# RWKV-7 preparation rewritten: sigmoid gates, a shifted read of the decay, the norm's root as exp of a logarithm, table sets loaded by hand

## The chip, the cores and the metric

The kernel runs as one program on 8 cores of one Trainium2 chip. Time is the device time of the slowest core, in microseconds. The runs before the change took 1128.78, 1107.14 and 1109.51 us; the median is 1109.51 us. The profile is of one further execution; it shows the slowest of its cores, core 2. The cores ended between 1075.6 and 1098.1 us, and the mean granted clock of the matrix engine was 0.89 to 0.91 on all of them.

## The reference

The reference is one decoder layer for a prompt of 2048 tokens and, with the same weights, a sample group of eight sequences with four new tokens each. One projection of the normalised input feeds three head groups: sliding-window attention, dilated attention, and RWKV-7 time mixing with six heads of 64. Their outputs go through an output projection and a squared-ReLU MLP. The change touches the third group alone, and there what is computed per token ahead of the recurrence:

```python
zs = (zc + (z_prev - zc) * w['c_mu']).astype(f32)
r, k, v, zw, za, zg = jnp.split(zs, C_SPLITS, axis=-1)
w_log = -softplus(-(w['c_w0'] + jnp.tanh(zw) @ w['c_w2'])) - 0.5
decay = jnp.exp(-jnp.exp(w_log))
a = sigmoid(w['c_a0'] + za @ w['c_a2'])
g = sigmoid(zg) @ w['c_g2']
kk = heads(k * w['c_k_k'])
kk = kk / jnp.maximum(jnp.sqrt(jnp.sum(kk * kk, axis=-1, keepdims=True)), 1e-12)
k = k * (1.0 + (a - 1.0) * w['c_k_a'])
# S_t = S_{t-1} diag(w_t) + (S_{t-1}(-kk_t)) (kk_t*a_t)^T + v_t k_t^T ;  y_t = S_t r_t
```

The log of the decay is therefore a negative constant times a sigmoid, the removal key kk is the scaled key over its norm within a head, and the learning rate a scales it again.

## The kernel before

Each core owns 256 prompt tokens and one sequence of the sample group. Four stages follow each other: the combined projection (to about 395 us on core 2), the two attentions (398 to 502 us), the RWKV block (502 to 855 us), and output projection with MLP (to the end). Since a core needs the recurrent state that precedes its own tokens, its RWKV block goes through all 2048 positions, in eight segments of 256 columns (`WSEG`); only in the last one (`full(seg)`) are outputs made. Features lie on the 128 partitions, three blocks of them (two heads each), so most tiles of a segment are 128 x 768.

**Within a segment** the recurrence is done in chunks of 64 columns. The *preparation* makes, from the shifted and mixed projection `zs`, five operands: the running sum of the log decay `cs` (a scan within each chunk, centred on the chunk's middle), its exponentials `De` (up to a column), `Dp` (up to the column before) and `Di` (inverse), the normalised key `kk`, and from these `al` (alpha = Dp * kk), `be` (beta = -a * kk * Di) and `ka` (kappa = k * Di). The Gram products `A` (beta against alpha, L2308) and `B` (kappa against alpha) follow on the matrix engine; the unit triangular matrices that come of `A` are inverted in blocks of 16 on GpSimd (L2789 to L2803), to which SyncE carries the diagonals through DRAM and back (L2819 to L2862); and the levels `Q`, `V1` to `V3`, `WU` and the state steps finish the segment.

**The order is written out by hand.** The list `PROMPT_ORDER` (L2116 to L2124) names steps with the number of segments by which each is ahead; `prompt_order()` expands it to one list of events, and each engine walks that list in program order and issues its own part (`tensor_walk`, `scalar_walk`, `vector_walk`, `pool_walk`). The preparation steps P0 to P13 stand in it two segments ahead of the finishing steps; P11 to P13 are the mixing and the tanh of the next segment. The 38 small steps of the sample group (`SampleRwkv`) are put behind preparation steps from segment 1 on. Nothing in an engine's queue is reordered at run time: a wait holds up all that stands behind it. The waits are counted semaphores, one for each engine (`V`, `S`, `E`, `G` for vector, scalar, matrix engine and GpSimd): `W_(V, "kkn", seg)` waits until vector has ended the step that carries the name `kkn` in segment `seg`.

**The preparation step by step**, with the lines that the prediction uses:

- P0, GpSimd: the shift, `zs` = previous token less this one, 1792 columns (2816 in the last segment), L2772. In GpSimd's queue it stands behind the inverse of the segment before; that inverse ends with a transposing copy.
- P13 and P1, vector: the mixing of `zs`; P13, scalar: tanh of the decay's low-rank input (L2565). The matrix engine multiplies it in P1 (L2458).
- P2, scalar: tanh of half the decay's argument (`lw`, L2573); GpSimd: `lw` * 0.5 + 0.5, a sigmoid (L2778). Scalar also scales the key into `kk` (L2590) and squares it into `tB` (L2591), block by block.
- P3, matrix engine: the argument of a (L2463). Vector: the scan (L2691), the chunk's middle, centring (L2697), and the sum without the column itself (L2699).
- P4, scalar: tanh for a (`av`), and the key's factor, of `av` with the halved parameters `hka`, `omka` (L2596).
- P5, scalar: the exponentials `emid` (L2580), `dend` (L2581), `De` (L2583, last segment alone), `Dp` (L2584), `Di` (L2586). Vector: the scaled key `kp` (L2702). Matrix engine: the sum of squares within a head (L2473).
- P6: vector clips the sum (L2705), scalar takes its square root (L2600), P7: vector the reciprocal (L2711). P8, matrix engine: the product that spreads the reciprocal to all features, `kback` (L2478).
- P9, vector: `kkn` (L2715), alpha (L2717), beta0 (L2720). P10: beta (L2724), kappa (L2726).

The root of the norm is this group:

```python
if i == 6:
    W_(V, "ssmax", seg)
    S.done(e.activation(ksum[:, :], ksum[:, :], ACT.Sqrt), "sroot", seg)
if i == 7:
    W_(S, "sroot", seg)
    V.done(e.reciprocal(ksum[:, :], ksum[:, :]), "sinv", seg)
```

After the last segment, `finish` normalises the outputs: variance, root (L2608), reciprocal (L2750). The constants of the block are loaded and made in `RwkvShared`, while the attention stage runs; its method `mix` (from L2943) is issued on vector at the end of that stage. Scalar's function tables are loaded by the compiler wherever a function of another set follows.

## Time and profile before

| | before |
| --- | --- |
| runs | 1128.78, 1107.14, 1109.51 us; median 1109.51 |
| profiled execution, its own time | 1100.2 us |
| its span (slowest core, core 2) | 1098.1 us |
| matrix engine busy | 907.8 us (83%) |
| weight loads busy (beside the products) | 830.1 us (76%) |
| vector busy | 643.2 us (59%) |
| scalar busy | 459.9 us (42%) |
| GpSimd busy | 366.4 us (33%) |
| DMA, mean | 114 GB/s |

The span is the time from the first to the last instruction of the core; the execution's own time is a little more than it. The shares of busy time are over the whole span and mix four stages with different limits, so a step is read in its own stretch of the timeline. In the views a group's line gives engine, line, operation, and the tiles as out<-in with their shapes, then busy time and the mean of one, then the idle time just before them and what ended it.

### The profile page before, as it was taken

What the parts mean: (1) busy time and instruction counts of PE and PEld (TensorE: products, weight loads), DVE (VectorE), ACT (ScalarE), POOL (GpSimd) and SP (SyncE); (2) the same over time, 40 slices, a digit from 0 to 9 for tenths busy, and PEclk for the clock granted to TensorE, in tenths of its full rate; (3) what the DMA queues carried; (4) which work ended last, traced back from release to release, by engine and by line L of the source; (5) the groups of instructions that cost most, each with busy time, mean ns of one, the idle gap of its engine ahead of it and who ended that gap; (6) DMA issues with size and microseconds to landing.
All of it is one profiled execution on the core that took longest, in us unless ns stands there. A gap on an engine that the chain in (4) does not pass through costs nothing. (4 is left out here: it accounts for less than half of the span.)

```text
span 1098.1 us, 27167 instructions; the slowest of 8 cores (1075.6 to 1098.1 us)
## 1 busy us (share of the span) xinstructions
PE 907.8 (83%) x11465; PEld 830.1 (76%) x11465; DVE 643.2 (59%) x1004; ACT 459.9 (42%) x772; POOL 366.4 (33%) x448
## 2 busy tenths in 40 slices
PE   3888999959999966776578898887867499999996
PEld 3887799859899954354467777776767399999996
DVE  3579487785875213345676763778623366664443
ACT  4656324314423215424564553665311244444331
POOL 2777267657640011121444541545230002220000
PEclk9999999969999987886587877998988799999998
DMA  9252445745666647151122111121112645555552
GB/s 281 78 171 76 169 130 129 178 117 128 133 174 129 135 128 248 56 133 47 42 57 43 32 44 20 50 69 25 26 18 91 99 134 175 186 180 182 180 174 97
DMA packets 100903, 125.27 MB, mean 114 GB/s; under 512 B 54728, under 2 KB 82572, under 8 KB 96944
## 3 DMA queue, kind: packets, MB, share of 16 engines
q1 hardware_dynamic: 100784, 123.55, 41.2%
q8 instruction: 91, 1.49, 0.6%
q14 instruction: 28, 0.23, 0.1%
HBM read 103.36 MB, written 20.16 MB: 112 GB/s over the span
## 5 line engine op out<-in xcount | busy, mean ns | idle before, releaser
L393 PE MATMUL p_bank<-p_hh,p_wh 128*128 128x342 f32 (+1 forms) x500 | 165.9, 332 | 20.7 <-DVE p_stage L789 16.5
L394 PE MATMUL p_bank<-p_hl,p_wh 128*128 128x342 f32 (+1 forms) x500 | 163.4, 327 | 0.0
L393 PEld LDWEIGHTS p_bank<-p_hh,p_wh 128*128 128x128 f32 x500 | 96.0, 192 | 26.7 <-issue 14.9
L3189 DVE TENSOR_TENSOR l_first_w_low<-l_first_w,l_wh 128x1024 fp32r<-128x1024 f32 x54 | 66.1, 1226 | 63.0 <-ACT l_wh L3138 63.0
L394 PEld LDWEIGHTS p_bank<-p_hl,p_wh 128*128 128x128 f32 x500 | 96.4, 193 | 0.0
L395 PE MATMUL p_bank<-p_hh,p_wal 128*128 128x342 f32 (+1 forms) x260 | 85.6, 329 | 0.0
L3138 ACT ACTIVATE l_wh<-l_first_w 128x1024 fp32r<-128x1024 f32 x54 | 57.0, 1057 | 66.0 <-DMA l_first_w<-w_late 59.8
L3260 POOL TENSOR_TENSOR l_u<-l_u 128x260 f32<-128x260 f32 x32 | 24.2, 757 | 162.5 <-DVE l_u L3213 162.5
L395 PE MATMUL p_bank<-p_hh,p_wsl 128*128 128x342 f32 x240 | 77.7, 324 | 0.0
L3109 PE MATMUL l_bank<-l_u_high,l_wh 128*128 128x260 f32 x256 | 73.6, 287 | 0.0
L3109 PE MATMUL l_bank<-l_h_high,l_wh 128*128 128x260 f32 x256 | 72.8, 284 | 0.6 <-DVE l_h_low L3203 0.6
L3110 PE MATMUL l_bank<-l_u_low,l_wh 128*128 128x260 f32 x256 | 72.4, 283 | 0.0
L3110 PE MATMUL l_bank<-l_h_low,l_wh 128*128 128x260 f32 x256 | 72.3, 282 | 0.0
L393 PE MATMUL p_bank<-p_wvh,p_xh 128*128 128x384 f32 (+2 forms) x136 | 50.9, 374 | 16.7 <-DVE p_xl L738 16.7
L547 POOL TENSOR_TENSOR p_squares<-p_squares 128x512 f32<-128x512 f32 (+3 forms) x34 | 45.2, 1329 | 38.9 <-ACT p_squares L586 37.5
L779 DVE TENSOR_TENSOR p_wal<-p_war,p_wh 128x1536 fp32r<-128x1536 f32 x15 | 34.5, 2303 | 39.9 <-POOL p_wsr L534 33.4
L789 DVE TENSOR_TENSOR p_stage<-p_stage,p_bank 128x342 f32<-128x342 f32 x105 | 50.1, 504 | 12.5 <-PE p_bank L395 8.7
L529 POOL TENSOR_TENSOR p_wsr<-p_war 128x512 f32<-128x512 f32 x15 | 28.0, 1869 | 87.6 <-PE p_bank L395 79.4
L3111 PE MATMUL l_bank<-l_u_high,l_first_w_low 128*128 128x260 f32 x192 | 54.2, 282 | 0.0
L3111 PE MATMUL l_bank<-l_h_high,l_first_w_low 128*128 128x260 f32 x192 | 54.1, 282 | 0.0
L2778 POOL TENSOR_SCALAR cp_lw<-cp_lw 128x768 f32<-128x768 f32 x8 | 6.7, 831 | 130.4 <-ACT cp_lw L2573 130.4
L395 PEld LDWEIGHTS p_bank<-p_hh,p_wal 128*128 128x128 f32 x260 | 49.8, 192 | 0.0
(431 smaller groups left out, 2638.5 us busy)
## 6 DMA issues: line engine op xcount, KB each, us to landing
l_first_w<-w_late SPq DMA_DIRECT2D x54, 512.0 KB, 4.6
p_war<-w_fm SPq DMA_DIRECT2D x20, 1024.0 KB, 6.9
l_wr<-w_late SPq DMA_DIRECT2D x18, 512.0 KB, 4.6
cp_z<-zseg SPq DMA_DIRECT2D x7, 899.5 KB, 4.8
p_rows<-x_chunk SPq DMA_DIRECT2D x4, 1368.0 KB, 10.4
zseg<-p_stage SPq DMA_DIRECT2D x35, 128.5 KB, 6.6
p_xr<-x_tile SPq DMA_DIRECT2D x8, 512.0 KB, 4.1
out_projT<-p_stage SPq DMA_DIRECT2D x9, 342.0 KB, 9.7
```

The source lines that it names most:

```text
L393: pe.matmul(out, wh_, mh, start=first, stop=False)
L394: pe.matmul(out, wh_, ml, start=False, stop=False)
L395: return pe.matmul(out, wl_, mh, start=False, stop=last)
L529: pool.tensor_tensor(s1, a21, a22, ALU.add).then_inc(summed, 1)
L547: pool.tensor_tensor(to[:, 0:k, 0:n], squares[:, 0:k, 0:n], squares[:, k:2 * k, 0:n], ALU.add).then_inc(folded, 1)
L779: dve.tensor_tensor(low, raw, wslot(wh[q % 2], A11, 3).bitcast(F32), ALU.subtract).then_inc(w_low, 1)
L789: dve.tensor_tensor(keep(q, to, n), keep(q, of, n), pbank(q, p, n), ALU.add).then_inc(joined, 1)
L3109: pe.matmul(out(n), w, high[:, k0 + k, :], start=(first and k == 0), stop=False)
L3110: pe.matmul(out(n), w, low[:, k0 + k, :], start=False, stop=False)
L3111: mm = pe.matmul(out(n), v, high[:, k0 + k, :], start=False, stop=(last and k == UNIT_K - 1))
L3138: act.activation(wh[u % NH][:, :, :], wr[u % NR], ACT.Copy).then_inc(w_high, 1)
L3189: dve.tensor_tensor(wl[u % NR], wr[u % NR], wh[u % NH][:, :, :].bitcast(F32), ALU.subtract).then_inc(w_low, 1)
```

## The change

The diff does the following, all in the RWKV block unless said otherwise.

- **Gates.** The three tanh gates of the prompt become the sigmoid function, with the parameter as bias instead of its half. GpSimd's two rescalings (`lw`, and `sg` in the last segment) go, and with them the halves in the factors of `kscale`, beta0 and beta; the scan waits for scalar's `lw` instead of GpSimd's.
- **Decay.** `cprev` (vector) and `Dp` (scalar) go. `De` gets a tile of its own with 65 columns for each chunk: column 0 is the exponential of the chunk's middle, columns 1 to 64 those of the centred sum. Alpha reads columns 0 to 63, `rho` (last segment) columns 1 to 64. `De` is thus made in every segment.
- **Key's scale.** The scaled copy of the key and its three squares go; scalar squares the key rows of `zs` in one pass over 768 columns. The square of the scale moves into the weights of the norm's sum (`ksumw`), the scale into those of the product that spreads it (`kback`, from a new constant that is transferred with the others); both are made in `mix`. `kkn` multiplies the key rows of `zs` itself, so the shift of the next segment gets a wait for `kkn`.
- **Norm's root.** The square root on scalar and the reciprocal on vector become a logarithm and an exponential with factor -0.5, both on scalar.
- **Tables.** A class `ActTable` remembers which set scalar holds and loads one by hand where another is needed: the square-root set at the start of the projection and of the MLP stage, the exponential set at the start of the attention stage, in the RWKV block the sigmoid set (which holds tanh) ahead of the gates, the set with exp and ln ahead of the exponentials, and the square-root set ahead of the last root and for two steps of the sample group. Each is issued ahead of the waits of what follows in the first two stages and the MLP; in the RWKV block it is issued where the function is, behind that step's waits.

```diff
+SQRT_SET, TANH_SET, EXP_SET = "sqrt_and_others", "sigmoid_and_others", "natural_log_exp_and_others"
+
+
+class ActTable:
+
+
+    def __init__(self):
+        self.held = None
+
+    def need(self, act, name):
+        if self.held != name:
+            act.preload_act_table_set(name)
+            self.held = name
...
+            ActTable().need(act, SQRT_SET)
...
+            ActTable().need(act, EXP_SET)
...
-        Dp, Di, kp, yc, y = lw, cs, tA, tA, kk
+        Di, kp, yc, y = cs, tA, tA, kk
         lift, gain = lw, av
         be_, ka_, al_ = ([big(f"{x}{i}") for i in range(2)] for x in ("be", "ka", "al"))
-        rho, bv, gg = map(big, ("rho", "bv", "gg"))
-        De = rho
+        bv, gg = map(big, ("bv", "gg"))
+        rho = lw
+        De = s.sb(n_("De"), [P, NP3 * NCH, CB + 1])
...
                     W_(S, "av", seg); W_(S, "gg", seg); W_(S, "kk2", seg)
                     for p in range(NP3):
-                        mm = e.matmul(pb[32 * p:32 * p + 32, 0, :], hsum[:, :], tB[:, p, :], start=True, stop=True)
+                        mm = e.matmul(pb[32 * p:32 * p + 32, 0, :], ksumw[:, p, :], tB[:, p, :], start=True, stop=True)
                     E.done(mm, "kksum", seg)
...
                 if i == 8:
-                    W_(V, "sinv", seg)
+                    W_(S, "sinv", seg)
                     for p in range(NP3):
-                        mm = e.matmul(pb[:, p, :], hback[:, p, :], ksum[:, :], start=True, stop=True)
+                        mm = e.matmul(pb[:, p, :], kback[:, p, :], ksum[:, :], start=True, stop=True)
                     E.done(mm, "kback", seg)
...
             def prepare(event, i, seg):
                 if i == FIRST_MIX:
                     W_(V, "mixed_w", seg); W_(E, "a_pre", seg - 1)
+                    need(e, TANH_SET)
                     S.done(e.activation(th[0:64, :], zs[0:64, 9, :], ACT.Tanh), "tanh", seg)
                     if full(seg):
-                        S.done(e.activation(sg[:, :], zs[:, 10, :], ACT.Tanh, scale=0.5), "sgate", seg)
+                        S.done(e.activation(sg[:, :], zs[:, 10, :], ACT.Sigmoid), "sgate", seg)
                 if i in (2, 4):
-                    name, src_, dst, base = {2: ("lw", "w_pre", lw, 0), 4: ("av", "a_pre", av, 3)}[i]
+                    name, src_, dst, base = {2: ("lw", "w_pre", lw, W0), 4: ("av", "a_pre", av, W0 + 3)}[i]
                     W_(E, src_, seg)
-                    W_(V, "alpha" if i == 2 else "beta0", seg - 1)
+                    W_(V, "scan" if i == 2 else "beta0", seg - 1)
+                    need(e, TANH_SET)
                     for p in range(NP3):
-                        a = e.activation(dst[:, p, :], pb[:, p, :], ACT.Tanh, scale=0.5, bias=hbias[:, base + p:base + p + 1])
+                        a = e.activation(dst[:, p, :], pb[:, p, :], ACT.Sigmoid, bias=pv(base, p))
                     S.done(a, name, seg)
                 if i == 5:
                     if full(seg):
                         W_(E, "g_pre", seg)
                         S.done(e.activation(gg[:, :, :], pb[:, :, :], ACT.Copy), "gg", seg)
-                    W_(V, "cprev", seg)
+                    W_(V, "centred", seg)
+                    need(e, EXP_SET)
                     S.done(e.activation(emid[:, :, chunks_of(seg)], cmid[:, :, :], ACT.Exp, scale=-DECAY), "emid", seg)
                     S.done(e.activation(dend[:, :, chunks_of(seg)], ends(cs[:, :, :], CB - 1), ACT.Exp, scale=-DECAY), "dend", seg)
-                    if full(seg):
-                        S.done(e.activation(De[:, :, :], cs[:, :, :], ACT.Exp, scale=-DECAY), "De", seg)
-                    S.done(e.activation(Dp[:, :, :], lw[:, :, :], ACT.Exp, scale=-DECAY), "Dp", seg)
+                    W_(V, "alpha", seg - 1)
+                    e.activation(De[:, :, 0:1], cmid[:, :, :].rearrange("p k b -> p (k b)").unsqueeze(2), ACT.Exp, scale=DECAY)
+                    S.done(e.activation(De[:, :, 1:CB + 1], by_chunk(cs[:, :, :]), ACT.Exp, scale=-DECAY), "De", seg)
                     W_(S, "dend", seg); W_(S, "De", seg)
                     S.done(e.activation(Di[:, :, :], cs[:, :, :], ACT.Exp, scale=DECAY), "Di", seg)
                 if i == 2:
-                    W_(V, "mixed", seg); W_(V, "beta0", seg - 1)
-                    for p in range(NP3):
-                        a = e.activation(kk[:, p, :], zs[:, 3 + p, :], ACT.Copy, scale=pv(KK, p))
-                        a2 = e.activation(tB[:, p, :], zs[:, 3 + p, :], ACT.Square, scale=pv(KK, p))
-                    S.done(a2, "kk2", seg)
+                    W_(V, "mixed", seg); W_(E, "kksum", seg - 1)
+                    S.done(e.activation(tB[:, :, :], zs[:, 3:6, :], ACT.Square), "kk2", seg)
                 if i == 4:
                     W_(S, "av", seg); W_(V, "kappa", seg - 1)
                     for p in range(NP3):
-                        a = e.activation(tA[:, p, :], av[:, p, :], ACT.Identity, scale=hka[:, p:p + 1], bias=omka[:, p:p + 1])
+                        a = e.activation(tA[:, p, :], av[:, p, :], ACT.Identity, scale=pv(KA, p), bias=oka[:, p:p + 1])
                     S.done(a, "kscale", seg)
                 if i == 6:
                     W_(V, "ssmax", seg)
-                    S.done(e.activation(ksum[:, :], ksum[:, :], ACT.Sqrt), "sroot", seg)
+                    need(e, EXP_SET)
+                    S.done(e.activation(ksum[:, :], ksum[:, :], ACT.Ln), "sln", seg)
+                    W_(S, "sln", seg)
+                    S.done(e.activation(ksum[:, :], ksum[:, :], ACT.Exp, scale=-0.5), "sinv", seg)
...
                     W_(E, "var", seg)
+                    need(e, SQRT_SET)
...
-                    W_(G, "lw", seg); W_(S, "Di", seg - 1); W_(V, "kappa", seg - 1); W_(S, "emid", seg - 1)
+                    W_(S, "lw", seg); W_(S, "Di", seg - 1); W_(V, "kappa", seg - 1); W_(S, "De", seg - 1)
...
-                    own("centred")
-                    V.done(e.tensor_tensor(lw[:, :, :], cs[:, :, :], lw[:, :, :], ALU.subtract), "cprev", seg)
...
-                if i == 7:
-                    W_(S, "sroot", seg)
-                    V.done(e.reciprocal(ksum[:, :], ksum[:, :]), "sinv", seg)
                 if i == 9:
                     W_(E, "kback", seg)
-                    W_(S, "kk2", seg)
-                    V.done(e.tensor_tensor(kk[:, :, :], kk[:, :, :], pb[:, :, :], ALU.mult), "kkn", seg)
+                    V.done(e.tensor_tensor(kk[:, :, :], zs[:, 3:6, :], pb[:, :, :], ALU.mult), "kkn", seg)
                     W_(S, "Di", seg); own("kkn"); W_(E, ("T", 1, 1), seg - 2)
-                    V.done(e.tensor_tensor(al[:, :, :], Dp[:, :, :], kk[:, :, :], ALU.mult), "alpha", seg)
+                    V.done(e.tensor_tensor(by_chunk(al[:, :, :]), De[:, :, 0:CB], by_chunk(kk[:, :, :]), ALU.mult), "alpha", seg)
                     if full(seg):
-                        V.done(e.tensor_tensor(rho[:, :, :], De[:, :, :], zs[:, 0:3, :], ALU.mult), "rho", seg)
-                    V.done(e.scalar_tensor_tensor(out=be[:, :, :], in0=av[:, :, :], scalar=1.0, in1=kk[:, :, :],
-                                                  op0=ALU.add, op1=ALU.mult), "beta0", seg)
+                        V.done(e.tensor_tensor(by_chunk(rho[:, :, :]), De[:, :, 1:CB + 1], by_chunk(zs[:, 0:3, :]), ALU.mult), "rho", seg)
+                    V.done(e.tensor_tensor(be[:, :, :], av[:, :, :], kk[:, :, :], ALU.mult), "beta0", seg)
                 if i == 10:
                     own("beta0")
-                    V.done(e.scalar_tensor_tensor(out=be[:, :, :], in0=be[:, :, :], scalar=-0.5, in1=Di[:, :, :],
+                    V.done(e.scalar_tensor_tensor(out=be[:, :, :], in0=be[:, :, :], scalar=-1.0, in1=Di[:, :, :],
                                                   op0=ALU.mult, op1=ALU.mult), "beta", seg)
                     V.done(e.tensor_tensor(ka[:, :, :], kp[:, :, :], Di[:, :, :], ALU.mult), "kappa", seg)
...
-                    W_(E, ("T", 2, 1), seg - 1)
+                    W_(E, ("T", 2, 1), seg - 1); W_(V, "kkn", seg - 1)
                     G.done(e.tensor_tensor(zs[:, zb, :], z[:, zb, 0, 0:W], z[:, zb, 0, 1:W + 1], ALU.subtract), "shift", seg)
-                if i == 1 and full(seg):
-                    W_(S, "sgate", seg)
-                    G.done(e.tensor_scalar(sg[:, :], sg[:, :], 0.5, 0.5, ALU.mult, ALU.add), "sgate", seg)
-                if i == 2:
-                    W_(S, "lw", seg)
-                    G.done(e.tensor_scalar(lw[:, :, :], lw[:, :, :], 0.5, 0.5, ALU.mult, ALU.add), "lw", seg)
...
-                       (self.idt[:, :], cst["ident"])]
+                       (self.idt[:, :], cst["ident"]), (self.kback[:, :, :], cst["krow"])]
...
+        dve.tensor_scalar(self.oka[:, :], par[:, KA:KA + 3], -1.0, 1.0, ALU.mult, ALU.add)
+        dve.tensor_tensor(self.kback[:, :, :], self.kback[:, :, :], self.hback[:, :, :], ALU.mult)
+        for p in range(NP3):
+            dve.tensor_scalar(self.ksumw[:, p, :], self.hsum[:, :], par[:, KK + p:KK + p + 1], par[:, KK + p:KK + p + 1],
+                              ALU.mult, ALU.mult)
         for p in range(NP3):
             dve.tensor_scalar(self.rko[:, p, :], self.hones[:, :], par[:, RK + p:RK + p + 1], None, ALU.mult)
...
+    give("cst_krow", np.broadcast_to(I["c_k_k"][0].reshape(1, NP3, P), (96, NP3, P)))
```

## Rows read from the trace of the kernel before

**Rows 1.** Busy time by stretch, RWKV stage: window, us, PE, PEld, DVE, ACT, POOL, clock, DMA, GB/s
```profile
502.00:855.00 353.00, 275.27 (x6928) 237.96 (x6928) 215.67 (x388) 167.97 (x375) 127.43 (x264) 0.82 0.19 43
```

**Rows 2.** The matrix engine's waits, 502 to 855 us: us in total, times, longest
```profile
PE cp_ring L2308 <- DVE cp_be L2724: 14.2, 4, 5.4
...
PE cp_pb L2478 <- DVE cp_ksum L2711: 10.8, 7, 4.2
```

**Rows 3.** Groups of instructions, 502 to 855 us
```profile
L2711 DVE RECIPROCAL cp_ksum<-cp_ksum 96x256 f32<-96x256 f32 x8 | 14.0, 1744 | 3.4 <-ACT cp_ksum L2600 3.4
...
L2699 DVE TENSOR_TENSOR cp_lw<-cp_cs,cp_lw 128x768 f32<-128x768 f32 x8 | 8.6, 1075 | 0.3
...
L2591 ACT ACTIVATE cp_tB<-cp_zs,rw_par 128x256 f32<-128x256 f32 x24 | 12.4, 517 | 0.0
...
L2600 ACT ACT_TABLE_LOAD x8 | 10.3, 1283 | 0.1
...
L2778 POOL TENSOR_SCALAR cp_lw<-cp_lw 128x768 f32<-128x768 f32 x8 | 6.7, 831 | 130.4 <-ACT cp_lw L2573 130.4
```

**Rows 4.** Timeline, segment 0: start us, us, engine, line, tiles, [idle before <-releaser]
```profile
512.64 0.20 ACT L2580 ACTIVATE cp_emid<-cp_cmid 128x12 f32<-128x12 f32 x1
...
513.59 0.82 ACT L2586 ACTIVATE cp_cs<-cp_cs 128x768 f32<-128x768 f32 x1
514.43 1.28 ACT L2600 ACT_TABLE_LOAD   x1
516.17 1.75 DVE L2711 RECIPROCAL cp_ksum<-cp_ksum 96x256 f32<-96x256 f32 x1 [0.56 <-ACT cp_ksum L2600]
...
517.98 2.93 PE L2478 MATMUL cp_pb<-cp_ksum,rw_hback 96*128 96x256 f32 x6 [4.24 <-DVE cp_ksum L2711]
...
514.05 3.17 POOL L2772 TENSOR_TENSOR cp_zs<-cp_z 128x1792 f32<-128x1792 f32 x1 [6.15 <-PE cp_ring L2324]
...
524.97 1.56 PE L2308 MATMUL cp_ring<-cp_al,cp_be 64*64 64x64 f32 x48 [4.07 <-DVE cp_be L2724]
```

**Rows 5.** Timeline of vector and GpSimd, segment 6, with an update of segment 5
```profile
707.62 0.21 POOL L2800 TENSOR_TENSOR l_mix<-l_mix,cp_tmp 96x14 f32<-96x14 f32 x1
...
741.69 0.96 DVE L2717 TENSOR_TENSOR cp_al<-cp_lw,cp_kk 128x768 f32<-128x768 f32 x1
...
741.84 0.89 POOL L2800 TENSOR_TENSOR l_mix<-l_mix,cp_tmp 96x14 f32<-96x14 f32 x1
...
743.58 6.09 DVE L2724 SCALAR_TENSOR_TENSOR cp_be<-cp_be,cp_cs 128x768 f32<-128x768 f32 x1
...
743.98 4.88 POOL L2772 TENSOR_TENSOR cp_zs<-cp_z 128x2816 f32<-128x2816 f32 x1
```

**Rows 6.** Timeline of vector, segment 1
```profile
550.87 2.68 DVE L2717 TENSOR_TENSOR cp_al<-cp_lw,cp_kk 128x768 f32<-128x768 f32 x1
```

**Rows 7.** Timeline, segment 5
```profile
708.82 3.23 DVE L2088 TENSOR_SCALAR cs_yc<-cs_yc,rw_par 128x4 f32<-128x4 f32 x3
...
708.81 1.56 PE L2478 MATMUL cp_pb<-cp_ksum,rw_hback 96*128 96x256 f32 x6 [1.13 <-DVE cp_ksum L2711]
...
716.33 0.93 PE L2308 MATMUL cp_ring<-cp_al,cp_be 64*64 64x64 f32 x48 [1.42 <-DVE cp_be L2724]
```

**Rows 8.** Timelines outside the segments: projection, attention, the tail, the last stage
```profile
9.30 1.28 ACT L566 ACT_TABLE_LOAD   x1 [9.30 <-DMA p_wvr<-w_v]
...
404.93 1.28 ACT L1534 ACT_TABLE_LOAD   x1 [11.54 <-DVE p_nb L1616]
...
494.73 0.67 DVE L2950 TENSOR_SCALAR rw_rko<-rw_hones,rw_par 128x128 f32<-128x128 f32 x3
...
498.09 0.61 DVE L1638 TENSOR_TENSOR p_mo<-p_o,p_rsb 128x256 f32<-128x256 f32 x1
...
848.35 0.47 ACT L2608 ACTIVATE cp_ksum<-cp_pb,rw_cc 96x256 f32<-96x256 f32 x1 [0.74 <-PE cp_pb L2496]
...
874.55 0.43 DVE L3197 TENSOR_TENSOR l_x<-l_x,l_bank 128x260 f32<-128x260 f32 x1 [12.60 <-DMA l_ones<-cst_ones]
```

24 lines of the change are left out of this document (19 added, 5 removed).

## The prediction

> **What bounds the kernel now.** I read the stretches first. The RWKV stage, which holds nearly all of the change, runs from 502 to 855 us; in it the matrix engine is busy for 275 of 353 us, vector for 216, scalar for 168 and GpSimd for 127 [rows 1]. So no engine is full, and what counts is what the matrix engine waits for. The list of waits says it: of 78 us without matmuls, 14.2 us lie before the first Gram product of a segment (L2308), waiting for beta (L2724), in four of the eight segments; 10.8 us lie before the product that spreads the key norm (L2478), waiting for its reciprocal (L2711), in seven [rows 2]. Both ends belong to the preparation that is rewritten. The reader should see in the group list what one instruction of that preparation costs [rows 3], and then in three timelines when it is on the path: segment 0 [rows 4], segment 6, read with segment 1 [rows 5, 6], and segment 5 [rows 7]. The last group holds the places outside the segments where the change adds or takes something [rows 8]. (I number segments 0 to 7 and use the core that the profile shows.)
>
> **The change part by part.** The sum is made against the profiled execution, 1100.2 us (its span is 1098.1). The median of the runs shown is 9.3 us above it, and the predicted time is that median plus the sum.
>
> Vector work removed: per segment the reciprocal (1.74 us) and the subtraction for the previous column (1.08 us) [rows 3]. GpSimd loses the rescaling of the decay, 0.83 us [rows 3]; in the inverse that follows in its queue the next thing awaited is a transfer, so I cost this at nothing. Scalar loses six short passes for the key (three of them at L2591, 0.52 us each [rows 3]) for one square over 768 columns at about the 0.82 us of another pass of that width [rows 4]. In segment 0 and later this stands before the matmul for a, whose result scalar has to await anyway: nothing on the path. The alpha and beta0 forms keep their 768 columns; the one-column shift changes only their address pattern. I take the 0.96 us of alpha [rows 5] for both.
>
> Norm root. Now: Di ends at 514.41, the square-root table is loaded from 514.43 to 515.71, and the reciprocal runs from 516.17 to 517.92 [rows 4]; so root and hand-over take 0.46 us, and the result comes 3.5 us after Di. After: the table (now for exp and ln) is loaded ahead of emid, Di ends 1.28 later and 0.2 later again for the extra column of De (a 12-column pass takes 0.20 [rows 4]) and one more wait of scalar for itself, about 0.1; then Ln and Exp, each at 0.46. That is 1.58 + 0.92 = 2.5 after the old end of Di: **1.0 us** earlier. The matrix engine waited 4.24 us there [rows 4], so all of it counts in segments 0 and 1 (equal waits: 10.8 less 1.1 in segment 5 [rows 7] leaves 9.7, two of 4.24 and four of 0.3). In the other segments the gain is the small wait: four times 0.3, **-1.2 us**.
>
> The shift on GpSimd (L2772) is the step that is moved. It gets a new wait, for kkn of the segment before, because kkn now reads the key rows of zs itself. Behind it in GpSimd's queue stands only the inverse, which awaits the diagonal transfers of the next Gram product; SP's next load of z awaits the mixing after the shift, one segment ahead. Who pays is vector: in segment 6 the shift ran from 743.98 for 4.88 us and beta, begun at 743.58, took 6.09 us [rows 5]; in segment 1 alpha took 2.68 [rows 6]. GpSimd also comes in between two vector operations: an update of 14 columns, 0.21 us alone, took 0.89 beside alpha, and was done before beta0 ended [rows 5]. So while the shift awaits kkn, it will be released just as alpha, beta0 and beta begin, and will get in before beta in every segment. Its 3.17 us [rows 4] now fall in segment 0 between 514.05 and 517.22, long before kkn, and in segment 5 they were spent on small sample operations (3.23 us for three [rows 7]) before kkn.
> - Segment 0: the matrix engine waits for beta (4.07 us [rows 4]), so the stall counts: +3.17. The first tanh now needs its own table, +1.28, since attention leaves the exp-and-ln set. With the root's 1.0: **+3.4 us**.
> - Segment 1: alpha's stall grows from 1.72 to 3.17, the root gives 1.0: **+0.4 us**.
> - Segment 5: root and product come 1.1 earlier and kkn 2.0 more, without the blocked sample operations; the stall adds 3.17: **+0.1 us**. The 1.42 us before L2308 [rows 7] stay.
> - Segment 6: the stall is already there (5.1 us): 0. Segments 2, 3, 4 and 7 are not among the four where the Gram product waits for beta [rows 2]: the matrix engine comes later than beta, so the stall, where new, is covered by its own work. If that cover is gone, 3.17 each in 3 and 4.
>
> The subtraction that goes (1.08 us) stands on vector ahead of the first evictions of V. Bounds 0 and 1.08 in each of segments 2 to 7; I take 0.3, as the matrix engine has other products there: **-1.8 us**.
>
> At the edges. Set-up: after it, a store's division follows on vector without idle (498.09 [rows 8]), so what is added is exposed: one product of 384 columns (half of a 768-column pass, 0.5) and three short ones (0.67 for three of 128 columns [rows 8], these have 32: 0.3), a tiny one more: **+0.9 us**. Tail: the root of the last normalisation (848.35, after an idle wait for its sums [rows 8]) now finds another set; the load follows the wait: **+1.28 us**. The two loads that end idle time at 9.30 and 404.93 [rows 8] move ahead of their waits; between 0 and -1.28 each, as later transfers may take it back: **-1.2 us** for both. The load at the head of the last stage is hidden beside the transfers that its first addition awaits until 874.55, 12.6 us idle [rows 8].
>
> One rule speaks against by-hand loads. The rows show 1.28 us for the switch, and 0.46 from its end to the reciprocal [rows 4]. The Trainium skill (ScalarE: Activation LUTs, What ACT_TABLE_LOAD costs) counts a further drain and says 2.66 us for every switch; by that, the two loads newly on the path (first tanh, tail) would cost 2.8 us more and the sum would be +4.6 instead of +1.9. The rows decide here, since nothing of that length stands between the load and the next instruction.
>
> Sum: -1.2 + 3.4 + 0.4 + 0.1 - 1.8 + 0.9 + 1.28 - 1.2 = **+1.9 us**: 1102.0 for a profiled execution, **1111 us** for the median.
>
> **The rivals.**
> - Forecast as above, 1111, own range 1106 to 1117: 0.52.
> - *Vector keeps the port.* If alpha, beta0 and beta run through and the shift comes after kappa, segment 0 gives +0.3, segment 1 -2.7, segment 5 -1.4 (all its wait), segment 6 -5.1; with -1.2, -1.8 and the edges (+1.0) -10.9: 1099. For it: beta follows within 0.1 us. Against: the update of 14 columns. 0.23.
> - *The preparation leaves the path.* Both waits of rows 2 vanish, -25.0, plus edges and tanh load, +2.3: 1087, 2.0% faster. Against it: half of the 14.2 us is the port. 0.05.
> - *Slower: the port stall uncovered everywhere.* Place: before beta, seven segments. Price 6 x 3.17 + 4.88 = 23.9, less 6.9 paid now, plus 3.5 of set-up and two loads, and 0.63 more for each of five Gram products that start after a wait (1.56 against 0.93 us [rows 4, 7]): +23.7, 1133, with no gain kept. It decides where the matrix engine reaches the Gram product within 3 us of beta. Against: rows 2 show four segments with no such wait. 0.06.
> - *A switch costs 2.66 us* in these places: 1114; the rows hardly bear it out. 0.02.
> - *Nothing moves:* gains and stalls fall where the next wait takes them up, 1109.5. For it: 78 us of idle time are spread over many waits. 0.12.
>
> **How the numbers follow.** The likeliest is 1111. The range, 1096 to 1122: below, vector keeps the port, with 3 us for the spread of medians (1107 to 1110); above, the forecast with stalls in segments 3 and 4 uncovered (6.3), the unknown terms at their ends (-1.8 and -1.2 both at zero) and 2 us of spread. What is left out is the two far cases and the tails, about 0.15. About 2% (22 us) is what a measurement of this kernel can tell from no change. Faster by that: 0.06 (the third case and a tail); slower: 0.07; between: 0.87.
>
> **What would show it.** Right: reciprocal and subtraction gone, the product that spreads the norm without wait from segment 2 on and with some 3.2 us in 0 and 1; the shift (L2772 before) starting within 0.2 us of kkn or of the end of the inverse, and one of alpha, beta0 or beta at about 4 us in segments 0 to 6; 1.28 us of table load ahead of the last root. Wrong: alpha to kappa in 4 us while the shift waits; the first Gram product without wait; or the matrix engine's busy time itself changed, which nothing here predicts.

## The result: 1.3% slower, and the profile after

The changed kernel ran at a median of 1120.24 us against 1108.33 us of the kernel before, measured beside it; the ratio is 1.0129, interval 1.0088 to 1.017, some 14 us. The ratios, here and below, are of fast executions alone; of the kernel before that leaves out the one of 1128.78 us. The forecast was +1.9 us, and its range ended at 1122, 1.1% above the median that it started from; the ratio lies just above that. The profiled execution took 1121.3 us, its slowest core (core 7) 1119.5 us.

Single cores differ by up to 33 us from one execution to the next, much of it ahead of the RWKV block. So I compare the medians of the eight cores for stretches that can be found in every trace: from the last product of the attentions to the first of the RWKV block ("entry"), from one first Gram product to the next ("to A0" ... "to A7", A3 being that of segment 3), and on to the first product of the last stage. All numbers are microseconds.

| kernel | entry | to A0 | A1 | A2 | A3 | A4 | A5 | A6 | A7 | to last stage | whole stretch |
| --- | --- | --- | --- | --- | --- | --- | --- | --- | --- | --- | --- |
| before | 2.6 | 21.9 | 31.9 | 31.8 | 39.9 | 48.3 | 36.9 | 32.9 | 31.8 | 74.4 | 351.5 |
| after | 4.8 | 24.2 | 31.7 | 30.8 | 44.1 | 51.4 | 38.2 | 32.9 | 32.1 | 76.8 | 368.4 |

The stretch is 16.9 us longer. The matrix engine is busy in it for as long as before, 272.4 against 272.7 us as medians of the cores, and idle for 96.0 instead of 79.8 us; so what has to be explained is waiting. (The last stage behind it was 4.3 us shorter, 231.9 against 236.2 us: its first addition waited 3.5 instead of 7.8 us for its transfer. In a second execution of the changed kernel it was not shorter, 237.8 us.) The matrix engine's waits show where. The columns are the wait's place and releaser, then us in total, times and the longest, core 7, from 516 us to the first products of the last stage:

```profile
PE cp_ring L2333 <- DVE cp_be L2750: 21.5, 5, 7.0
PE cp_pb L2483 <- ACT cp_th L2595: 9.6, 3, 4.5
PE cp_pb L2503 <- ACT cp_ksum L2632: 7.5, 2, 4.3
...
PE cs_bank L1857 <- ACT cs_av L1961: 4.5, 1, 4.5
...
PE cs_bank L1905 <- ACT cs_tok L1980: 2.7, 1, 2.7
```

Against [rows 2], core 2 before, the wait for beta has grown from 14.2 to 21.5 us and from four segments to five; that for the norm's root fell from 10.8 us in seven segments to 7.5 in two. As medians of the cores the waits for beta were 4.1, 2.8, 3.0, 1.2 and 5.4 us in segments 0, 1, 2, 5 and 6 before (segment 2 had none on cores 2 and 6 alone), and are 7.0, 4.2, 2.5, 2.4 and 5.2 us now; segments 3, 4 and 7 have none in either kernel. New among the long ones is the wait for `cs_av`, the sample group's gate.

The groups that answer to [rows 3] (group, busy us and mean ns of one, idle time before it):

```profile
L2747 DVE TENSOR_TENSOR cp_be<-cp_av,cp_kk 128x768 f32<-128x768 f32 x8 | 30.8, 3844 | 0.0
...
L2798 POOL TENSOR_TENSOR cp_zs<-cp_z 128x1792 f32<-128x1792 f32 (+1 forms) x7 | 28.4, 4052 | 78.4 <-DVE cp_kk L2742 78.4
...
L109 ACT ACT_TABLE_LOAD x21 | 26.9, 1283 | 18.0 <-DVE cp_zs L2714 8.4 <-PEq L2216 5.7 <-DVE cs_ksum L2053 3.0
```

Beta0 takes 3.84 us instead of some 0.95, the shift waits for `kkn` each time, and ahead of the 21 table loads scalar stands idle for 18.0 us. Of these, 5.7 lie at the start of the last stage; in the other 12.3 scalar waits for something, and the load comes behind that wait. Ahead of the compiler's 19 loads in this part of the kernel before, eight of which are in [rows 3], it was 0.2 us.

Segment 0 of the same core, as [rows 4] (start, us, engine, line, tiles, idle before):

```profile
515.98 2.90 PE L2483 MATMUL cp_pb<-cp_th,rw_w 64*128 64x256 f32 x6 [4.49 <-ACT cp_th L2595]
...
530.16 2.93 PE L2503 MATMUL cp_pb<-cp_ksum,rw_kback 96*128 96x256 f32 x6 [3.21 <-ACT cp_ksum L2632]
...
534.18 0.96 DVE L2744 TENSOR_TENSOR cp_al<-cp_De,cp_kk 128x768 f32<-128x768 f32 x1
534.25 3.92 POOL L2798 TENSOR_TENSOR cp_zs<-cp_z 128x1792 f32<-128x1792 f32 x1 [37.14 <-DVE cp_kk L2742]
535.06 3.93 DVE L2747 TENSOR_TENSOR cp_be<-cp_av,cp_kk 128x768 f32<-128x768 f32 x1
...
540.12 1.56 PE L2333 MATMUL cp_ring<-cp_al,cp_be 64*64 64x64 f32 x48 [7.04 <-DVE cp_be L2750]
...
543.75 1.28 ACT L109 ACT_TABLE_LOAD   x1 [1.16 <-DVE cp_zs L2714]
545.05 0.42 ACT L2595 ACTIVATE cp_th<-cp_zs 64x256 f32<-64x256 f32 x1
```

The root ends the wait at 3.21 instead of 4.24 us. The shift starts 0.07 us after alpha, needs 0.75 us more than alone, and beta0 takes 3.0 us more than alone; the Gram product has waited 7.04 us. Then scalar first waits for the mixing (releaser `cp_zs`) and only then loads the tanh's table.

Segment 3 holds what the forecast did not look at:

```profile
630.11 1.28 ACT L109 ACT_TABLE_LOAD   x1
631.41 0.57 ACT L1961 ACTIVATE cs_av<-cs_bank,rw_hbias 128x4 f32<-128x4 f32 x3
632.00 1.28 ACT L109 ACT_TABLE_LOAD   x1
632.03 1.45 PE L1857 MATMUL cs_bank<-cs_sg,rw_g 128*128 128x4 f32 x6 [4.54 <-ACT cs_av L1961]
...
642.80 3.93 DVE L2747 TENSOR_TENSOR cp_be<-cp_av,cp_kk 128x768 f32<-128x768 f32 x1
...
646.65 0.15 DVE L2053 TENSOR_SCALAR cs_ksum<-cs_bank 96x4 f32<-96x4 f32 x1
646.82 1.28 ACT L109 ACT_TABLE_LOAD   x1 [2.99 <-DVE cs_ksum L2053]
...
648.73 1.44 PE L1857 MATMUL cs_bank<-cs_ksum,rw_hback 96*128 96x4 f32 x6 [4.21 <-DVE cs_ksum L2056]
```

The sample's gate for a is a tanh that now falls between two uses of the exp-and-ln set: two loads, and the matrix engine stands 4.54 us. A few microseconds later the sample's norm queues behind the stalled beta0, and its square-root table is loaded behind that wait. This load costs nothing: from the clipped sum (L2053) to the product it is 2.08 us, on all cores, as in the kernel before, since the reciprocal between them stands on vector behind beta and kappa in either case.

### The profile page after: what moved, and what is told of

Its sections match the earlier page's. It is cut to its first block and busy times, and to the rows that moved or that the text cites. A ratio compares the mean times of both kernels' runs of the same rounds, so it can differ in the third digit from the quotient of the medians.

```text
span 1119.5 us, 27124 instructions; the slowest of 8 cores (1087.5 to 1119.5 us)
## 1 busy us (share of the span) xinstructions
PE 922.8 (82%) x11465; PEld 844.8 (75%) x11465; DVE 632.0 (56%) x993; ACT 454.7 (41%) x749; POOL 359.3 (32%) x439
## 5 line engine op out<-in xcount | busy, mean ns | idle before, releaser
L408 PE MATMUL p_bank<-p_hh,p_wh 128*128 128x342 f32 (+1 forms) x500 | 168.7, 337 | 27.0 <-DVE p_stage L805 18.6
L409 PE MATMUL p_bank<-p_hl,p_wh 128*128 128x342 f32 (+1 forms) x500 | 166.3, 333 | 0.0
L408 PEld LDWEIGHTS p_bank<-p_hh,p_wh 128*128 128x128 f32 x500 | 99.0, 198 | 32.3 <-issue 17.9
L409 PEld LDWEIGHTS p_bank<-p_hl,p_wh 128*128 128x128 f32 x500 | 99.3, 199 | 0.0
L410 PE MATMUL p_bank<-p_hh,p_wal 128*128 128x342 f32 (+1 forms) x260 | 88.2, 339 | 0.0
L3288 POOL TENSOR_TENSOR l_u<-l_u 128x260 f32<-128x260 f32 x32 | 24.2, 756 | 155.6 <-DVE l_u L3241 155.6
L795 DVE TENSOR_TENSOR p_wal<-p_war,p_wh 128x1536 fp32r<-128x1536 f32 x15 | 34.5, 2303 | 36.6 <-POOL p_wsr L549 32.1
L2798 POOL TENSOR_TENSOR cp_zs<-cp_z 128x1792 f32<-128x1792 f32 (+1 forms) x7 | 28.4, 4052 | 78.4 <-DVE cp_kk L2742 78.4
L410 PEld LDWEIGHTS p_bank<-p_hh,p_wal 128*128 128x128 f32 x260 | 52.2, 201 | 0.0
## 6 DMA issues: line engine op xcount, KB each, us to landing
p_rows<-x_chunk SPq DMA_DIRECT2D x4, 1368.0 KB, 10.8
```

The source lines that it names most:

```text
L408: pe.matmul(out, wh_, mh, start=first, stop=False)
L409: pe.matmul(out, wh_, ml, start=False, stop=False)
L410: return pe.matmul(out, wl_, mh, start=False, stop=last)
L795: dve.tensor_tensor(low, raw, wslot(wh[q % 2], A11, 3).bitcast(F32), ALU.subtract).then_inc(w_low, 1)
L2798: G.done(e.tensor_tensor(zs[:, zb, :], z[:, zb, 0, 0:W], z[:, zb, 0, 1:W + 1], ALU.subtract), "shift", seg)
```

## Experiments

Two theories, and a rival. *Shift*: the wait for `kkn` puts the shift beside beta0, and that is most of it. *Loads*: the tables loaded by hand stand behind their waits and between the sample's steps. *Clock*: the kernel is merely granted less clock. Whole stretches, the matrix engine's idle time in them (both as medians of the cores of one execution), and ratios to the kernel before on the same chip, for all runs:

| run | whole stretch | idle in it | ratio to before |
| --- | --- | --- | --- |
| kernel before | 351.5 | 79.8 | 1 |
| changed kernel, first and second time | 368.4, 371.8 | 96.0, 94.5 | 1.0129, 1.0164 [1.0084, 1.0245] |
| loads ahead of their waits | 364.6 | 88.8 | 1.0124 [1.0076, 1.0171] |
| shift after kappa | 367.1 | 85.3 | 1.0132 [1.0094, 1.0171] |
| sample's steps moved | 366.5 | 93.0 | 1.0106 [1.0069, 1.0144] |
| these three, sample's root, set-up | 352.8 | 75.9 | 1.0024 [0.9998, 1.005] |
| the same, shift left at kkn | 359.9 | 84.1 | 1.0021 [0.9986, 1.0056] |
| before, and the wait for kkn | 363.2 | 86.5 | 1.0068 [1.0028, 1.0107] |
| changed kernel, shift split | 360.5 | 83.5 | 1.0086 [1.0055, 1.0117] |
| before, shift split | 350.6 | 76.8 | 0.9983 [0.9943, 1.0022] |
| all edits, shift split | 348.6 | 73.8 | 0.9919 [0.9886, 0.9952] |
| the same, waits filled, too much | 356.4 | 61.3 | 0.9955 [0.9919, 0.9992] |
| the same, waits filled to size | 344.7 | 63.6 | 0.9862 [0.9814, 0.991] |

What is not idle time is busy time. It is spent on the same products in all of these kernels but the last two, where products without use are added to it, and yet its median runs from 272.4 to 281.8 us. So a few microseconds in the whole stretch can come of the products' pace alone; the idle time shows more closely what an edit did to the waits.

### The loads ahead of their waits

```diff
-                    W_(V, "mixed_w", seg); W_(E, "a_pre", seg - 1)
                     need(e, TANH_SET)
+                    W_(V, "mixed_w", seg); W_(E, "a_pre", seg - 1)
...
+            table.need(act, TANH_SET)
             act.wait_ge(c_in, 16 * n_consts)
```

> The changed kernel with every table load of the RWKV block put ahead of the waits of its step (the first one ahead of the wait for the constants, the last root's ahead of the wait for yc), and without the load at the head of the last stage, whose set is then held already. Theory loads (a load that stands behind its wait adds its 1.28 us to the path): the product for the decay's argument waits 1.4 instead of 2.55 us in segments 1 and 2, the last spread of the norm 0.4 instead of 1.67 us, the first product of the last stage 5.2 instead of 6.36 us, the first tanh comes 1.28 us earlier; with the sample's root some 7 us from the start of the RWKV block to the first product of the last stage, and 3 to 7 us in the time. Theory shift (GpSimd's shift is what costs): those waits shrink but the Gram waits of segments 0, 1 and 6 stay at 7.0, 4.2 and about 5 us, and the time falls by less than 2 us. Rival clock (the changed kernel is slower because it is granted less clock): no change beyond 2 us.

Core 0, segments 0 and 1:

```profile
521.82 1.56 PE L2333 MATMUL cp_ring<-cp_al,cp_be 64*64 64x64 f32 x48 [7.04 <-DVE cp_be L2750]
526.07 2.93 PE L2483 MATMUL cp_pb<-cp_th,rw_w 64*128 64x256 f32 x6 [1.41 <-ACT cp_th L2595]
554.33 1.56 PE L2333 MATMUL cp_ring<-cp_al,cp_be 64*64 64x64 f32 x48 [4.22 <-DVE cp_be L2750]
558.58 1.56 PE L2483 MATMUL cp_pb<-cp_th,rw_w 64*128 64x256 f32 x6 [1.44 <-ACT cp_th L2595]
```

The waits for tanh fall from 2.55 to the 1.41 us of before, the Gram waits stay. The idle time fell by 7.2 us, as the theory of loads expected; the stretch gained only 3.8 us, because the products kept the engine busy for 275.4 instead of 272.4 us. The entry stayed at 4.7: the first load cannot start before the block does.

### The shift after kappa

```diff
-                    W_(E, ("T", 2, 1), seg - 1); W_(V, "kkn", seg - 1)
+                    W_(E, ("T", 2, 1), seg - 1); W_(V, "kappa", seg - 1)
```

> The changed kernel with one edit: GpSimd's shift waits for kappa of the segment before instead of kkn, so that no two-operand work of the preparation runs beside it. Theory shift: beta0 takes 0.95 us instead of 3.93 in every segment (5.6 to 6.2 in segment 6); the wait before the first Gram product goes from 7.0 to 4.1 us in segment 0, from 4.2 to 1.2 in segment 1, from 2.5 to 0 in 2, from 2.4 to about 0 in 5 and from 5 to about 0.5 in 6; some 3 + 3 + 2.5 + 2.4 + 4.5 = 15 us less at the end of the RWKV block if the mixing and tanh of the next segment are not late, 5 to 15 us in the time. Theory loads: stalls go, but the waits for the tanh take them up, as the mixing now stands 3 to 4 us later; under 4 us. Rival clock: no change beyond 2 us.

```profile
520.55 1.56 PE L2333 MATMUL cp_ring<-cp_al,cp_be 64*64 64x64 f32 x48 [4.06 <-DVE cp_be L2750]
526.93 2.92 PE L2483 MATMUL cp_pb<-cp_th,rw_w 64*128 64x256 f32 x6 [3.54 <-ACT cp_th L2595]
552.21 1.56 PE L2333 MATMUL cp_ring<-cp_al,cp_be 64*64 64x64 f32 x48 [1.25 <-DVE cp_be L2750]
```

The stalls went as expected: the Gram waits are 4.06 and 1.25 us. But the mixing and the tanh's load now stand behind a later shift, and the next product waits 3.54 instead of 2.55 us; in segment 6 the 5 us won came back in the next segment (37.7 us to A7 instead of 32.1). The net gain is 1.3 us, and the time is the same. That the waits for the tanh take the gain up, as the theory of loads had it, is only a part of this: the idle time fell by 10.7 us all the same, but the products took 281.8 instead of 272.4 us. The granted clock of the cores was 0.867 to 0.897 over this execution, against 0.884 to 0.905; why is open.

### The sample's steps moved

The sample's steps 0 to 13 start one preparation step earlier, so that its gate for a stands beside the prompt's.

```diff
-                if e[0] == "prepare" and step < SampleRwkv.STEPS and s >= SAMPLE_FROM:
+                from_ = s >= SAMPLE_FROM if name != "P11" else s >= SAMPLE_FROM - 1 and s != SAMPLE_FROM
+                if e[0] == "prepare" and step < SampleRwkv.STEPS and from_:
```

> The changed kernel with the sample group's first 14 steps one preparation step earlier (they start behind the last preparation step of the round before and skip one at the end of their round; the others stay), so that its gate for a falls beside the prompt's gate for a and its exponentials beside the prompt's. Theory loads: the two table loads between Di and the norm's logarithm in segment 3 go, the matrix engine's wait for the sample's gate falls from 4.5 to about 1.4 us or less and the values' products behind it run 1 to 2 us shorter in all, as the clock stays up: 3 to 5 us at the first Gram product of segment 3 and 2 to 5 us in the time. Rival: the wait goes to the next thing of the sample (its norm's root), and under 1.5 us is left.

The wait is down to 1.4 us, what it was before the change (core 0):

```profile
609.54 1.00 PE L1857 MATMUL cs_bank<-cs_sg,rw_g 128*128 128x4 f32 x6 [1.44 <-ACT cs_av L1961]
```

A2 to A3 fell from 44.1 to 39.7 us, as expected, and so to the 39.9 us of before, though the stall of beta0 is still there. The whole stretch fell only by 1.9, within the 3.4 us by which the changed kernel's own two traces differ; its idle time fell by 3.0.

### The three together, and with the shift left at kkn

Both runs also make the sample's root exp of a logarithm and move the scaling of the norm's weights from the end of the attentions to the head of the RWKV block.

> The three edits together, with the sample's norm root as exp of a logarithm too (no square-root table there, no reciprocal), and the two products of the set-up that scale the norm's weights moved from the end of the attention stage to vector's idle time at the head of the RWKV block. If the three costs are separate they add: 7 + 10 to 15 + 4 us less at the end of the RWKV block than the changed kernel, 12 to 20 us in the time after what the transfers at the head of the last stage take back: about 1100 to 1108, at or a little below the kernel before. If they hide one another: not more than the best of the three.

> All edits but the shift's: it waits for kkn as in the changed kernel, while the loads stand ahead of their waits, the sample's steps are moved and its root is exp of a logarithm, and the set-up's two products are moved. The three edits alone shortened the stretch from the end of attention to the last stage by 3.1, 2.0 and 1.4 us, together by 16. If loads and sample's gate hide each other and the shift is nearly separate, this gives 10 to 13 us of the 16; if the shift's stall is what everything else hides behind, 4 to 7 us.

Without the shift's edit 8.5 of the 16.9 us are gone and the ratio is 1.0021; A2 to A3 is 35.5 us, less than before the change. By the stretch the loads, the late shift and the sample gave 3.8, 1.3 and 1.9 us alone and 15.6 together, which looks like more than their sum. By the idle time they add up, about: 7.2, 10.7 and 3.0 us alone, 20.1 together, and 11.9 without the shift's edit; the rest is the products' pace. What the two added edits give no run shows separately. The late shift takes another 7.1 us off the stretch and nothing off the time.

### The kernel before with the change's one wait

```diff
                     W_(E, ("T", 2, 1), seg - 1)
+                    W_(V, "kkn", seg - 1)
```

> The kernel before with the one wait that the change adds: the shift waits for kkn of the segment before; nothing else is changed. It prices the moved step alone: beta0 or beta at about 3.9 us in segments 0 to 5, the first Gram wait 7 us in segment 0 and 4.2 in segment 1, and 4 to 6 us on the RWKV block, 0.3 to 0.6% on the time. If the moved shift is the whole cause of the slower kernel: 13 us and 1.2%. If it is none of it: 0 to 2 us.

Slowest core (core 3), segment 3:

```profile
620.27 3.93 DVE L2720 SCALAR_TENSOR_TENSOR cp_be<-cp_av,cp_kk 128x768 f32<-128x768 f32 x1
621.31 1.28 ACT L1953 ACT_TABLE_LOAD   x1
624.12 0.15 DVE L2030 TENSOR_SCALAR cs_ksum<-cs_bank 96x4 f32<-96x4 f32 x1
...
624.30 0.20 ACT L1953 ACTIVATE cs_ksum<-cs_ksum 96x4 f32<-96x4 f32 x1 [1.70 <-DVE cs_ksum L2030]
...
626.19 1.44 PE L1839 MATMUL cs_bank<-cs_ksum,rw_hback 96*128 96x4 f32 x6 [4.22 <-DVE cs_ksum L2033]
```

One wait costs the kernel before 0.68% (0.28 to 1.07), more than the 4 to 6 us expected: 11.7 us of the stretch, 4.8 of them from A2 to A3. Of the 11.7 us, 6.7 are idle time and 4.8 busy time (medians, 277.5 instead of 272.7). Here one also sees what the compiler's own load does: at 621.31, ahead of the wait, and done before the sum is there.

The 4.8 us from A2 to A3 are for the most part not waiting: as medians the idle time there grew from 6.7 to 7.2 us, the busy time from 33.7 to 37.6. Core 4, that stretch in the kernel before and then with the wait (columns as in [rows 1]):

```profile
583.26:621.35 38.09, 31.25 (x822) 27.58 (x826) 28.73 (x67) 24.55 (x62) 15.04 (x33) 0.90 0.22 46
```

```profile
586.98:631.51 44.53, 38.03 (x822) 33.90 (x826) 28.82 (x67) 24.64 (x62) 16.92 (x33) 0.74 0.20 40
```

The same 822 products keep the matrix engine busy for 38.03 instead of 31.25 us, and it is idle for 6.5 instead of 6.8 us. All the difference is the granted clock, 0.74 instead of 0.90. It does not always come with this wait: in the changed kernel, which has it too, the products from A2 to A3 took 33.9 us in the first execution, against 33.7 before.

### The shift in two instructions

```diff
+                    for zb, name in ((slice(9, 10), "shift_w"), (slice(3, 9), "shift")):
+                        if name == "shift_w":
+                            W_(E, "a_pre", seg - 1); W_(S, "tanh", seg - 1)
+                        else:
+                            W_(V, "kp", seg - 1); W_(S, "kk2", seg - 1); W_(E, ("T", 2, 1), seg - 1); W_(V, "kappa", seg - 1)
+                        G.done(e.tensor_tensor(zs[:, zb, :], z[:, zb, 0, 0:W], z[:, zb, 0, 1:W + 1], ALU.subtract), name, seg)
```

(In the last segment the slices reach over all blocks.) This was put into three kernels.

> The changed kernel with the shift alone mended: in two instructions, the tanh's rows first, the others waiting for kappa; loads, sample and set-up as changed. The kernel before with the change's wait on kkn got 11.7 us longer from the end of attention to the last stage and 0.68% slower, of 16.9 us and 1.3% for the whole change. If the moved shift is the larger part in the changed kernel too: 6 to 11 us less in that stretch than the changed kernel's 368.4, and a ratio of 1.003 to 1.007. If the loads take the gain up, as they did with the late shift in one piece (367.1): under 3 us, and a ratio of 1.01.

> The kernel before with one edit: the shift in two instructions, the tanh's rows first, the other rows waiting for kappa of the segment before. If the meeting of shift and preparation costs the kernel before what its Gram waits show (2.8 us in segment 1, 3.0 in 2, 5.4 in 6, each with 1.2 to 0.2 left), the RWKV block gets 1.5 + 3 + 5 = 9.5 us shorter and the time 0.5 to 0.9% less. If other waits take it up: under 3 us and no difference in the time.

> The kernel with all edits, and the shift in two instructions: the rows that the tanh needs (256 columns, 512 in the last segment) go first, with the waits that concern them alone; the other rows (1536, 2304 columns) wait for kappa as before in the trial with all edits. Theory (there the late shift gave back through the mixing and the tanh what the Gram product gained: waits of 2.3 and 3.3 us before the product for the decay's argument in segments 1 and 2, and 37.5 instead of 31.8 us from the Gram product of segment 6 to that of 7): these waits fall to 1.4 us or less, segment 6 to 7 to 32 or 33 us, the RWKV block becomes 6 to 9 us shorter than with all edits alone, and the time lies 0.3 to 0.8% under the kernel before. Rival (the matrix engine's clock or the transfers of the last stage take it back): the block shorter by under 3 us, or the last stage longer by as much as the block is shorter; the ratio stays at 1.00.

In the changed kernel it takes 7.9 us off the stretch, as the first theory had it, while the ratio of 1.0086 lies between the two theories; the idle time fell by 12.5 us, and the products took 278.8 instead of 272.4. A2 to A3 stays long, 45.9 us: there the stall is not what counts, as it was 39.7 with the stall left and the sample's gate moved. In the kernel before it changes nothing (350.6 against 351.5 us; 0.9983): what A1, A2 and A6 gain, A3 and A7 give back. With all edits the kernel is faster than before, 0.9919; A6 to A7, however, is 37.1 us, against 31.8 before, and 37 to 38 us in every kernel with a late shift. Core 0 of the kernel with all edits and the split shift, in stretches of 4 us (columns as in [rows 1]) and by products:

```profile
737.00:741.00 4.00, 2.30 (x60) 2.12 (x60) 3.98 (x6) 0.40 (x2) 1.96 (x1) 0.50 0.21 19
741.00:745.00 4.00, 4.00 (x34) 2.76 (x29) 3.80 (x10) 0.47 (x2) 0.00 (x0) 0.50 0.27 26
...
734.00 0.93 PE L2333 MATMUL cp_ring<-cp_al,cp_be 64*64 64x64 f32 x48 [1.69 <-DVE cp_be L2750]
...
739.60 1.56 PE L2333 MATMUL cp_ring<-cp_al,cp_ka 64*64 64x64 f32 x48 [1.70 <-DVE cp_GAo L2669]
741.12 0.91 PE L2468 MATMUL cp_ring<-cp_Sd,cp_MT 64*64 64x64 f32 x12
...
749.68 0.56 PE L2468 MATMUL cp_ring<-cp_Sd,cp_MT 64*64 64x64 f32 x12
```

The same places in core 0 of the kernel before:

```profile
752.00:756.00 4.00, 4.00 (x130) 3.48 (x125) 3.33 (x10) 0.99 (x3) 0.41 (x1) 0.93 0.22 28
...
748.08 1.56 PE L2308 MATMUL cp_ring<-cp_al,cp_be 64*64 64x64 f32 x48 [4.71 <-DVE cp_be L2724]
...
752.82 0.51 PE L2443 MATMUL cp_ring<-cp_Sd,cp_MT 64*64 64x64 f32 x12
...
757.85 0.62 PE L2443 MATMUL cp_ring<-cp_Sd,cp_MT 64*64 64x64 f32 x12
```

The wait for beta at A6 is 1.69 instead of 4.71 us. Then the product of kappa newly waits 1.70 us for vector, and the clock stays at 0.50 up to 745 us, where in the kernel before it was back at 0.93 from 752 us on, 4 us after the Gram product: from the first to the second of the products with the decayed state (L2468, L2443 before) the same work takes 8.56 us (741.12 to 749.68) instead of 5.03, without a wait in either. So on this core a new wait and the clock take back what A6 gained. Why the clock comes back later here is open.

### The second time, and the clock

> The changed kernel as it is, beside the others on one chip: a ratio of 1.009 to 1.017 to the kernel before, and 365 to 371 us from the end of attention to the last stage as the median of the cores, if the first measurement and its trace are typical.

It agrees: 371.8 us, 1.0164, with a wide interval.

The last two runs add products without use in the matrix engine's waits of segments 0 and 1 of the kernel with all edits and the split shift. This is the edit of the second of them; the first had more of these products in fewer places.

```diff
+                if i in (1, 3, 5, 8) and seg < 2:
+                    fill({1: (14, 5), 3: (5, 2), 5: (5, 5), 8: (12, 12)}[i][seg])
...
+                if kind == "A" and seg < 2:
+                    fill((16, 4)[seg])
```

> The kernel with all edits and the split shift, with products without use (128 x 128, into the sample's bank, which is not used yet) in the matrix engine's long waits of segments 0 and 1: 24 before the product for the decay's argument, the spread of the norm and the first Gram product of segment 0, 20 and 10 before the last two of segment 1. It prices the granted clock: if those segments are long because the waits take the clock to half speed, the clock of segments 0 and 1 goes from 0.50 to above 0.8, the spread of the norm from 2.93 to 1.56 us, and the two segments get 5 to 10 us shorter, the time 0.4 to 0.9% less than without (0.9919). If the clock follows something else: the products without use only add to the busy time, and the two segments stay at 21.2 and 29.7 us or get longer.

> As the run before it with products without use, but cut to the waits: each of them takes two passes, so 24 took 5.5 to 7.2 us in waits of 3.2 to 4.1 us and held up what they were to speed up (segment 0 went from 21.2 to 29.0 us, while its clock rose from 0.50 to 0.82). Now 14, 5, 5, 12 and 16 of them ahead of the products for the decay's and a's arguments, the norm's sum and its spread and the first Gram product of segment 0, and 5, 2, 5, 12 and 4 in segment 1. If the clock's level is what those segments pay for their waits: the spread of the norm takes 1.56 instead of 2.93 us, segment 0 goes from 21.2 to 16 to 18 us, segment 1 from 29.7 to 25 to 27 us, and the time from 0.992 to 0.985 to 0.99 of the kernel before. If the products cost what they give: both segments within 1.5 us of 21.2 and 29.7 and the time at 0.99 to 0.995.

Segments 0 (from the tanh) and 1 on the slowest cores, without, with the larger and with the smaller filling, and the product that spreads the norm in segment 1, without and with the smaller:

```profile
505.30:527.06 21.76, 11.32 (x72) 7.11 (x73) 11.01 (x17) 9.91 (x22) 0.61 (x1) 0.50 0.15 50
527.06:556.77 29.71, 21.19 (x361) 16.42 (x361) 14.82 (x24) 15.33 (x32) 14.85 (x33) 0.52 0.19 48
...
549.82 2.93 PE L2503 MATMUL cp_pb<-cp_ksum,rw_kback 96*128 96x256 f32 x6 [3.21 <-ACT cp_ksum L2632]
```

```profile
502.10:530.93 28.83, 26.24 (x212) 23.89 (x211) 12.07 (x17) 9.85 (x21) 0.94 (x2) 0.80 0.13 37
530.93:557.49 26.56, 20.84 (x422) 17.88 (x421) 14.12 (x23) 15.21 (x32) 13.94 (x33) 0.87 0.19 52
```

```profile
500.90:521.65 20.75, 18.84 (x170) 16.49 (x170) 11.36 (x17) 9.88 (x21) 0.61 (x1) 0.94 0.17 55
521.65:546.87 25.22, 20.58 (x416) 17.43 (x417) 15.57 (x24) 15.22 (x32) 15.07 (x30) 0.93 0.18 47
...
541.16 1.56 PE L2507 MATMUL cp_pb<-cp_ksum,rw_kback 96*128 96x256 f32 x6 [1.41 <-ACT cp_ksum L2636]
```

Clock 0.50 is the lower of the engine's two levels, 1.2 GHz; without filling, the engine is at it nearly throughout (0.50 and 0.52). With the waits filled to size the clock is 0.94 and 0.93, the spread of the norm takes 1.56 us, and segment 1 is 4.5 us shorter. The larger filling raised the clock as well, but stood in the way in segment 0. In segment 0 the smaller one gained little, since filler stood ahead of the tanh's product for longer than its wait. The kernel runs at 0.9862 of the kernel before, the fastest here, though its interval touches that without filler; its last stage, too, was 5 us shorter in the trace (230.9 against 235.8), which the filler does not explain.

## Why the forecast was wrong

Right: the root. In segment 0 the wait for it is 3.21 instead of 4.24 us, the 1.0 us of the sum. In segment 1 core 7 shows 4.29 us, no less than before, but only because the products ahead of it ended sooner there. Core 4 of the second execution kept the matrix engine busy for 21.18 us from A0 to A1, just as core 4 of the kernel before, and waited 1.0 us less (before, then after); core 0 of that execution was busy for 18.11 us and waited 4.29.

```profile
543.21 2.93 PE L2478 MATMUL cp_pb<-cp_ksum,rw_hback 96*128 96x256 f32 x6 [4.25 <-DVE cp_ksum L2711]
```

```profile
548.60 2.93 PE L2503 MATMUL cp_pb<-cp_ksum,rw_kback 96*128 96x256 f32 x6 [3.21 <-ACT cp_ksum L2632]
```

Right too are the place and kind of the stall: the shift is released at `kkn`, loses to alpha and stops one of the next operations, 3.0 us in segments 0 to 5, 4.7 to 5.3 in segment 6. The Trainium skill (SBUF — State Buffer, Who interferes with whom) has the rule: an instruction of vector with two inputs in SBUF and one of GpSimd that reads SBUF share a port pair, and whoever issues first holds it for the whole instruction. The rows agree: beta0 ends 0.82 us after the shift (538.99 and 538.17), and its own time is 0.96. The entry (+2.2 us against 0.9 + 1.28) and the tail's root (+1.28) came as priced, and no switch cost 2.66 us: the function follows the load by 0.02 us. The load at the head of the last stage delays its first product by 1.1 us, but the first addition still waits for its transfer, as forecast. Nearly all the signs that the forecast named for being right came, then. They were signs of the root, the stall and the tail; none of them watched the loads within the segments.

Wrong, in order of size:

- **"The first tanh now needs its own table"**, as the only exposed load beside the tail's: this is the step that failed. Loads were counted, not placed; the sum had 2.56 us for two. A load by hand behind a wait added 1.1 us at the tanh of segments 1 and 2, 0.8 at that of segment 7, and 1.1 at a product of the sample group in segment 5 (3.1 instead of 2.0 us of wait, and 2.0 again with the loads ahead). And the sample's gate, which shared the old set with the exponentials, needs two loads between two uses of the new one: 3.2 us in the matrix engine's queue. The idle time of the matrix engine grew by 16.2 us, where the forecast's terms for this stretch make 3.1. With the loads ahead, the sample's steps moved, its root rewritten and the set-up moved, 11.9 of these 16.2 us were gone, with the shift still where the change had put it, and the ratio was 1.0021; where the shift was mended already, the same edits took 11.9 us off the stretch (360.5 to 348.6). That 1.0021 meets the forecast (1.0017) so closely is in part luck: the stretch of that run was still 8.4 us longer than before.
- **"The stall, where new, is covered by its own work."** For the Gram product that held: segments 3, 4 and 7 have no wait for beta. But the list of waits [rows 2] named the Gram product alone. In segment 3 the sample's norm stands on vector behind beta0, and the matrix engine waits for it, 4.5 us as a median instead of 3.5; and in segment 5 it waits 2.4 instead of 1.2 us for beta, where the sum had 0.1. Put into the kernel before, the moved shift cost 6.7 us of idle time, where the sum had 3.2 us in segment 0 and 1.4 in segment 1, and 4.8 us of busy time. This last, the clock, was a term of zero ("which nothing here predicts"). In the changed kernel it was zero in the first execution (272.4 against 272.7 us) and again 4.8 us in the second (277.5); on what it depends is open.
- The load of the exp-and-ln set between the gates and the exponentials stands in scalar's chain in every segment; A3 to A4 stayed 2 to 5 us above before in all kernels with the new sets. The wait for `cs_tok`, behind it on scalar, grew from 1.8 to 3.5 us in the median of the cores (2.7 on core 7, above). No run undid this alone, so it is argued, not shown. Nor does any run show the 1.8 us that the sum took off for the subtraction.

The rival that ended slower had the place right and the extent too large: the Gram product waits for beta in five segments, not in seven. The rival *clock* is out for the first execution of the changed kernel, whose products kept the engine busy no longer than before.
